# A Trainium2 kernel of two mixed layers: column halves between stages, other banks for one FFN block, block-diagonal tiles made earlier

## The chip, the cores and the metric

The kernel runs on one core of a Trainium2 chip. Its time is the device time of one execution in microseconds (us). A core has five engines that run their own instruction streams in order and meet at semaphores: TensorE (PE in the profile; PEld is its weight load), VectorE (DVE), ScalarE (ACT), GpSimd (POOL) and SyncE (SP). Matrix products land in PSUM, in eight banks of 128 x 512 float32; everything else is in SBUF or in the device memory.

## What is computed

256 tokens of width 1024 pass two layers in float32. Layer 0 has a gMLP mixer and a dense SwiGLU FFN, layer 1 an mLSTM mixer and eight SwiGLU experts, of which each token takes two. Each layer ends with a gated per-layer embedding (PLE).

```
for i in range(2):
    h = rms_norm(x, norm_mix[i])
    x = x + (gmlp_mixer(h, ...) if i == 0 else mlstm_mixer(h, ...))
    h = rms_norm(x, norm_ffn[i])
    x = x + (swiglu(h, fd_w_gate, fd_w_up, fd_w_down) if i == 0 else moe_swiglu(h, ...))
    g = sigmoid(rms_norm(x, norm_ple[i]) @ ple_w_gate[i])
    x = x + g * (p[i] @ ple_w_proj[i])
return rms_norm(x, norm_final)
# swiglu(h) = (silu(h @ w_gate) * (h @ w_up)) @ w_down, inner width 2816
# mlstm: xm, z = h @ w_in; xc = silu(conv(xm)); q, k, v are block-diagonal products (blocks of 4) of xc, xc, xm
```

## The kernel before

Weights are read as float32 in units of 8 KB a partition through a ring of slots (seven until late in the kernel) filled by SyncE's queue. A float32 product is made of three faster ones: ScalarE rounds each unit to a high part (`weights_hi`, `split_hi`, L677, three buffers in turn), VectorE takes the low part (`weights_lo`, `split_lo`, L1027), and TensorE runs three matmuls for each product (`mm3`, L1639 to L1641: high by high, high by low, low by high). A split is two operations, one for each half of a unit. `unit_used` counts the units that TensorE is through with; it frees slots and high buffers. The 256 tokens stand in two row tiles (NT = 2) of 128, the width of 1024 in two column halves of 512 (CW), one PSUM bank each; a row tile's output is two banks, so a stage's output sits in four.

The program of each engine is written out by hand, in the order in which it runs. The stages are: gMLP input (units `U_GIN`) and output (`U_GOUT`, eight groups of features, one unit each, each gated by VectorE ahead of its unit), dense FFN (`U_FFN`, 11 blocks of 256 inner features: two units for gate and up and one for the down projection, which runs two blocks later), PLE of layer 0 (`U_PLE0`, one unit that projects the embedding and four of the gate), mLSTM (`U_MIN`, `U_MOUT`), experts (`U_MOE`), PLE of layer 1.

Between two stages stands a joint. VectorE adds the four finished banks to x (`x_res`, `add_to_x`, L1118; in the PLE it first multiplies by the sigmoid, L1263 and L1265); `turn` (L1672) has TensorE transpose x in 16 pieces into banks 4 to 7, two pieces of 128 features in each, waiting for all of x; ScalarE writes the high part of the turned x out of each bank (`hT_hi`, `turn_hi`, L692), VectorE the low part (`hT_lo`, `turn_lo`, L1088). `normalise` (L687 on ScalarE, L1048 to L1052 and a Newton iteration at L1033 to L1037 on VectorE) makes the norm's `rstd`, which is applied to the products.

In the FFN, gate and up of every block go to banks 0 and 1 (one for each row tile, gate left, up right). ScalarE applies SiLU (L775), VectorE multiplies (`hidden`, L1240), and before the next block TensorE waits for that (`hid_ready`), as the banks are read by it; TensorE then transposes the hidden tile (L1851), and the down projection adds up in banks 4 to 7. In the mLSTM, xm gets its convolution on VectorE (`xc_and_z`, L1306) and a SiLU on ScalarE (L834). q, k and v come from products with block-diagonal 128 x 128 tiles (`blockdiag`, `project`, L1893) that GpSimd spreads out of the folded weights `qkv_w` (L640). It makes 32, in room for 16, once the mLSTM's `rstd` is there, and each further eight when `bd_used` says that a set is used up. `qkv_w` is folded by VectorE during the FFN's block 7 (`folds_ready`).

## Time and profile before

| what | value |
|---|---|
| median of 3 runs (lowest to highest) | 1441.15 us (1441.02 to 1442.3) |
| the profiled execution, and its span | 1441.97 us, 1440.2 us |
| TensorE busy | 1399.4 us, 97% of the span |
| VectorE, ScalarE, GpSimd busy | 1151.4, 889.2, 59.4 us |
| granted TensorE clock, mean | 0.991 of full speed |

The span is the time from the first to the last instruction that the profile of that execution shows. Busy times overlap. The bracket behind a row of a timeline is the time that the engine was idle before the row's first instruction, and what ended it.

### The profile page before, as it was taken

To read this page: it belongs to the slowest core of one execution; us is meant where nothing else is said; L and a number is where in the kernel's file an instruction comes from. 1 tells how busy PE (TensorE), PEld (TensorE's weight loads), DVE (VectorE), ACT (ScalarE), POOL (GpSimd) and SP (SyncE) were. 2 spreads that over 40 slices of the span, in tenths; PEclk is the share of its full clock that TensorE was granted. 3 is DMA by queue.
4 is the path that set the end of the run, shared out by engine and by line. 5 is a ranking of instruction groups with operands and counts; after the bars stand their busy time and mean duration, and the time that the engine had idled before them with its cause. 6 is when DMAs were issued, how large, how long until landed. Compare 5 with 4: busy or idle time off the path is not lost.

```text
span 1440.2 us, 18660 instructions
## 1 busy us (share of the span) xinstructions
PE 1399.4 (97%) x7233; PEld 1186.8 (82%) x7233; DVE 1151.4 (80%) x1448; ACT 889.2 (62%) x1099; POOL 59.4 (4%) x89
## 2 busy tenths in 40 slices
PE   8999999999899999999999999999999999999996
PEld 7897778888699987888888888888888888888875
DVE  6676755655786578789999998998989999989886
ACT  5344434434644445477777777777777777777763
POOL 2200300000041000010000000000000000000000
PEclk9999999999999999999999999999999999999998
DMA  9744775555433324669999999999999999999931
GB/s 352 250 163 147 241 281 177 193 185 176 146 131 107 115 88 139 263 249 406 384 356 374 353 358 384 355 359 365 363 368 361 358 372 358 346 380 360 362 124 44
DMA packets 142426, 392.20 MB, mean 272 GB/s; under 512 B 13217, under 2 KB 40289, under 8 KB 142081
## 3 DMA queue, kind: packets, MB, share of 16 engines
q1 hardware_dynamic: 138096, 377.01, 72.0%
q0 software_dynamic: 3504, 12.13, 2.6%
q10 hardware_dynamic: 736, 1.84, 0.4%
q8 instruction: 58, 0.95, 0.3%
q14 instruction: 32, 0.25, 0.1%
HBM read 383.60 MB, written 7.34 MB: 271 GB/s over the span
## 4 chain that ended last, share of the span: by engine, by line
PE 89%; DVE 8%; ACT 2%; issue 1%; DMA 0%; DVEq 0%; ACTq 0%
PE bank L1639 27%; PE bank L1640 26%; PE bank L1641 26%; DVE weights_lo L1027 3%; PE bank L2123 1%; PE bank L1906 1%; DVE hT_lo L1088 1%; PE bank L1981 1%; PE bank L2082 1%; PE bank L2083 1%; PE bank L1893 1%; PE bank L1672 1%; PE bank L1792 0%; PE bank L1896 0%; PE bank L2149 0%
## 5 line engine op out<-in xcount | busy, mean ns | idle before, releaser
L1027 DVE TENSOR_TENSOR weights_lo<-raw_weights,weights_hi 128x1024 fp32r<-128x1024 f32 x708 | 827.7, 1224 | 90.5 <-ACT weights_hi L677 87.5
L677 ACT CAST weights_hi<-raw_weights 128x1024 fp32r<-128x1024 f32 x708 | 705.4, 1054 | 193.3 <-PE bank L1641 186.9
L1639 PE MATMUL bank<-weights_hi,gathered_hi 128*128 128x512 f32 (+1 forms) x784 | 290.1, 370 | 0.4 <-DVE weights_lo L1027 0.4
L1640 PE MATMUL bank<-weights_hi,gathered_lo 128*128 128x512 f32 (+1 forms) x784 | 288.9, 368 | 0.0
L1641 PE MATMUL bank<-weights_lo,gathered_hi 128*128 128x512 f32 (+1 forms) x784 | 288.4, 368 | 0.0
L1639 PEld LDWEIGHTS bank<-weights_hi,gathered_hi 128*128 128x128 f32 x784 | 147.6, 188 | 26.3 <-DVE weights_lo L1027 1.0
L1641 PEld LDWEIGHTS bank<-weights_lo,gathered_hi 128*128 128x128 f32 x784 | 147.4, 188 | 25.2
L1640 PEld LDWEIGHTS bank<-weights_hi,gathered_lo 128*128 128x128 f32 x784 | 147.6, 188 | 24.8
L1639 PE MATMUL bank<-weights_hi,expert_hiddenT_hi 128*128 128x512 f32 x352 | 141.1, 401 | 0.0
L1641 PE MATMUL bank<-weights_lo,expert_hiddenT_hi 128*128 128x512 f32 x352 | 139.1, 395 | 0.0
L1640 PE MATMUL bank<-weights_hi,expert_hiddenT_lo 128*128 128x512 f32 x352 | 139.1, 395 | 0.0
L1639 PE MATMUL bank<-weights_hi,hT_hi 128*128 128x512 f32 x304 | 120.0, 395 | 7.9 <-DVE hT_lo L1088 3.2
L1641 PE MATMUL bank<-weights_lo,hT_hi 128*128 128x512 f32 x304 | 118.7, 390 | 0.0
L1640 PE MATMUL bank<-weights_hi,hT_lo 128*128 128x512 f32 x304 | 118.6, 390 | 0.0
L1639 PE MATMUL bank<-hT_hi,weights_hi 128*128 128x256 f32 x384 | 110.7, 288 | 2.8 <-DVE weights_lo L1027 1.4
L1640 PE MATMUL bank<-hT_hi,weights_lo 128*128 128x256 f32 x384 | 108.6, 283 | 0.0
L1641 PE MATMUL bank<-hT_lo,weights_hi 128*128 128x256 f32 x384 | 108.6, 283 | 0.0
L1641 PEld LDWEIGHTS bank<-weights_lo,expert_hiddenT_hi 128*128 128x128 f32 x352 | 66.1, 188 | 15.9
L1640 PEld LDWEIGHTS bank<-weights_hi,expert_hiddenT_lo 128*128 128x128 f32 x352 | 66.2, 188 | 14.5
L1639 PEld LDWEIGHTS bank<-weights_hi,expert_hiddenT_hi 128*128 128x128 f32 x352 | 66.2, 188 | 14.5
L1639 PEld LDWEIGHTS bank<-hT_hi,weights_hi 128*128 128x128 f32 x384 | 73.6, 192 | 3.9 <-issue 3.4
L1639 PEld LDWEIGHTS bank<-weights_hi,hT_hi 128*128 128x128 f32 x304 | 57.3, 189 | 22.5 <-issue 4.4
(309 smaller groups left out, 1618.6 us busy)
## 6 DMA issues: line engine op xcount, KB each, us to landing
raw_weights<-in_fe_w_down SPq DMA_DIRECT2D x176, 512.0 KB, 5.1
raw_weights<-in_fe_w_gate SPq DMA_DIRECT2D x128, 512.0 KB, 5.1
raw_weights<-in_fe_w_up SPq DMA_DIRECT2D x128, 512.0 KB, 5.0
raw_weights<-in_fe_w_gate SPq DMA_DIRECT2D x48, 384.0 KB, 4.1
raw_weights<-in_fe_w_up SPq DMA_DIRECT2D x48, 384.0 KB, 4.1
raw_weights<-in_ga_w_in SPq DMA_DIRECT2D x32, 512.0 KB, 9.8
raw_weights<-in_mb_w_in SPq DMA_DIRECT2D x32, 512.0 KB, 4.2
raw_weights<-in_fd_w_gate SPq DMA_DIRECT2D x22, 512.0 KB, 3.7
```

The costliest lines, as they stand in the source:

```text
L677: a.copy(whi[:, u % HIS, half], raw[:, slot_of(u), half]).then_inc(hi_ready, 1)
L1027: d.tensor_tensor(wlo[:, slot_of(u), half], raw[:, slot_of(u), half], whi[:, u % HIS, half].bitcast(F32), ALU.subtract).then_inc(lo_ready, 1)
L1088: ins = d.scalar_tensor_tensor(out=hTl[:, kk, :], in0=ps[4 + kp][:, T * k:T * (k + 1)], scalar=vec_b[:, g0 + kk:g0 + kk + 1], in1=hTh[:, k ...
L1639: m.matmul(o, sh, mh, start=start, stop=False, **kw)
L1640: m.matmul(o, sl, mh, start=False, stop=False, **kw)
L1641: return m.matmul(o, sh, ml, start=False, stop=stop, **kw)
L1672: ins = m.transpose(ps[4 + k // 2][:, (k % 2) * T + t * P:(k % 2) * T + (t + 1) * P], x[:, t, k * P:(k + 1) * P], ident[:])
L1893: ins = m.matmul(bank[:, k * T:(k + 1) * T], bd, xc(4 * i + cc)[:, 0, :], start=True, stop=True)
L1906: ins = m.matmul(ps[7][:, t * 2 * H:(t + 1) * 2 * H], src[:, f0 + t * P:f0 + (t + 1) * P], w_gate[:, j * KI + c, :], start=c == 0 and j == ...
L1981: ins = m.matmul(ps[2 + t][:, 0:DH + 1], pw[:, c0:c0 + P], vh[:, s, :], start=n == 0, stop=n == len(srcs) - 1)
L2082: m.matmul(ps[b0 + h][:], pickT[:, t, :], yh[:, h * CW:(h + 1) * CW], start=True, stop=False)
L2083: m.matmul(ps[b0 + h][:], pickT[:, t, :], yl[:, h * CW:(h + 1) * CW], start=False, stop=True).then_inc(e_back, 1)
```

## The change

It has four parts.

1. At four joints (gMLP output to FFN, FFN to PLE, PLE to mLSTM, mLSTM output to experts) the last two units of the stage before run together in `last_two`: the left column half of both units, then the right half of both. Between the right halves of the first and of the second unit `turn_half(r, 0)` transposes the left half of x (eight transposes); `turn_half(r, 1)` stands inside the first work of the next stage. VectorE's and ScalarE's programs are put in halves to match (`turn_lo_pair`, `turn_hi_pair`), with weight splits between them.
2. Gate and up of FFN block 1 go to banks 4 and 5 (`gu_bank`), so that TensorE waits for the first hidden tile only before block 2.
3. GpSimd makes all 32 block-diagonal tiles in one go, in two areas (`blockdiag_a`, `blockdiag_b`), as soon as `qkv_w` is folded, without waiting for `rstd` or `bd_used`.
4. The first gating output unit runs one row tile after the other, and the wait for the eighth scaled u tile (`u_scaled`) stands before the second one instead of before the unit.

Around these: the router logits go to bank 3, the gain of the experts' input is applied within `normalise`, and the turn of the second embedding moves behind the mLSTM's unit 5. The core of the diff ("..." marks what is left out):

```diff
-        blockdiag = at("blockdiag", O_XN, [P, 2, 2, 4, P])
+        blockdiag_a = at("blockdiag_a", O_LENT + 24 * KB, [P, 2, 2, 4, P])
+        blockdiag_b = at("blockdiag_b", O_LENT + 8 * KB, [P, 2, 2, 4, P])
+        def blocks(i, j):
+            return (blockdiag_a, blockdiag_b)[i // 2][:, i % 2, j]
...
+        TURN_BANKS = {XR_GMLP: (4, 5, 6, 7), XR_FFN: (4, 5, 6, 7), XR_PLE0: (4, 6, 5, 7), XR_MLSTM: (4, 6, 5, 7),
+                      XR_MOE: (5, 6, 7, 4), XR_PLE1: (4, 5, 6, 7)}
+        def gu_bank(b):
+            return 4 if b == 1 else 0
...
-            pool.wait_ge(rstd_ready, XR_MLSTM + 1)
             for i in range(KI // 4):
-                if i >= 2:
-                    pool.wait_ge(bd_used, i - 1)
                 for j, w in enumerate((qkv_w[:, 0], qkv_w[:, 2])):
-                    o = blockdiag[:, i % 2, j, :, :].rearrange("p c (m d) -> p c m d", d=QB)
+                    o = blocks(i, j).rearrange("p c (m d) -> p c m d", d=QB)
...
+                        else:
+                            act.wait_ge(hid_ready, NT * b)
...
+                            a.activation(sg[:, t, :], ps[gu_bank(b) + t][:, 0:FB], ACT.Silu, scale=rstd[:, t:t + 1]).then_inc(silu_done, 1)
                         split_hi(un + 2)
...
+            add_to_x(0, 0, U_FFN, 0)
             split_lo(U_FFN + 1)
-            add_to_x(0, 0, U_FFN)
-            turn_lo(XR_FFN, 2 * KD, 1)
+            turn_lo_pair(XR_FFN, 2 * KD, 1, 0)
+            turn_lo_pair(XR_FFN, 2 * KD, 1, 1)
+            add_to_x(0, 0, U_FFN, 1)
             split_lo(U_FFN + 2)
+            turn_lo_pair(XR_FFN, 2 * KD, 1, 2)
+            turn_lo_pair(XR_FFN, 2 * KD, 1, 3)
+            split_lo(U_FFN + 3)
             normalise(XR_FFN)
-            split_lo(U_FFN + 3)
             def fold_gate(j, dst):
...
-            add_to_x(4, 1, U_PLE0)
+            add_to_x(4, 1, U_PLE0, 0)
+            turn_lo_pair(XR_PLE0, 4 * KD, 2, 0)
+            turn_lo_pair(XR_PLE0, 4 * KD, 2, 1)
+            add_to_x(4, 1, U_PLE0, 1)
...
             newton3 = newton[:].rearrange("p (t h) -> p t h", t=NT)
             def mlstm():
-                turn_lo(XR_MLSTM, KD, 3)
                 split_lo(U_MIN + 2)
+                turn_lo_pair(XR_MLSTM, KD, 3, 2)
+                turn_lo_pair(XR_MLSTM, KD, 3, 3)
                 normalise(XR_MLSTM)
...
+            def turn_half(r, h):
+                pe.wait_ge(x_ready, 4 * r - 2 + 2 * h)
+                for kp in (2 * h, 2 * h + 1):
+                    for k in (2 * kp, 2 * kp + 1):
+                        for t in range(NT):
+                            ins = m.transpose(ps[TURN_BANKS[r][kp]][:, (k % 2) * T + t * P:(k % 2) * T + (t + 1) * P],
+                                              x[:, t, k * P:(k + 1) * P], ident[:])
+                    ins.then_inc(turned, 1)
...
                 ins.then_inc(unit_used, 1)
+            def last_two(u0, sh, sl, b0, input_ready, r):
+                for h in range(2):
+                    for n in range(2):
+                        u = u0 + n
+                        if h == 0:
+                            input_ready(n)
+                            pe.wait_ge(lo_ready, 2 * u + 2)
+                        for t in range(NT):
+                            for kk in range(2):
+                                w0 = kk * D + h * CW
+                                ins = mm3(ps[b0 + 2 * t + h][:], sh(n, kk, t), sl(n, kk, t), hi(u)[:, w0:w0 + CW],
+                                          lo(u)[:, w0:w0 + CW], start=False, stop=n == 1 and kk == 1)
+                            if n == 1 and (h, t) != (1, 1):
+                                ins.then_inc(sums, 1)
+                        if h == 1:
+                            ins.then_inc(unit_used, 1)
+                            if n == 0:
...
-            for g in range(G):
+            for g in range(G - 2):
                 pe.wait_ge(gated_lo, g + 1)
+                if g == 0:
+                    pe.wait_ge(lo_ready, 2 * U_GOUT + 2)
+                    for t in range(NT):
+                        if t == 1:
+                            pe.wait_ge(u_scaled, 8)
+                        for kk in range(2):
+                            for h in range(2):
+                                w0 = kk * D + h * CW
+                                ins = mm3(ps[2 * t + h][:], ghi[:, t, kk, :], glo[:, kk, t * P:(t + 1) * P],
+                                          hi(U_GOUT)[:, w0:w0 + CW], lo(U_GOUT)[:, w0:w0 + CW], start=kk == 0, stop=False)
+                    ins.then_inc(unit_used, 1)
+                    mix(4)
...
                 if g + 4 < G:
                     mix(g + 4)
+            last_two(U_GOUT + G - 2, lambda n, kk, t: ghi[:, t, 2 * (G - 2 + n) + kk, :],
...
-                turn(XR_FFN)
-                for b in range(NB + 2):
+                for b in range(NB + 1):
                     if b < NB:
-                        if b:
+                        if b == 2:
+                            pe.wait_ge(hid_ready, NT)
+                        elif b > 2:
...
-                                    ins = mm3(ps[t][:], hTh[:, k, t * P:(t + 1) * P], hTl[:, k, t * P:(t + 1) * P],
+                                    ins = mm3(ps[gu_bank(b) + t][:], hTh[:, k, t * P:(t + 1) * P], hTl[:, k, t * P:(t + 1) * P],
                                               hi(u)[:, kk * CW:(kk + 1) * CW], lo(u)[:, kk * CW:(kk + 1) * CW],
                                               start=k == 0, stop=k == 7)
+                                if b == 0 and hf == 0 and t == 0:
+                                    turn_half(XR_FFN, 1)
...
+                    if 2 <= b < NB:
                         pe.wait_ge(hidT_lo, b - 1)
                         rows_out(U_FFN + down_pos[b - 2], lambda kk, t: hidTh[:, b % 2, kk, t * P:(t + 1) * P],
-                                 lambda kk, t: hidTl[:, b % 2, kk, t * P:(t + 1) * P], 4, b == 2, b == NB + 1)
+                                 lambda kk, t: hidTl[:, b % 2, kk, t * P:(t + 1) * P], 4, b == 2, False)
                     if b == NB - 2:
                         turn_embedding(0)
+                assert down_pos[NB - 1] == down_pos[NB - 2] + 1
+                last_two(U_FFN + down_pos[NB - 2], lambda n, kk, t: hidTh[:, (NB + n) % 2, kk, t * P:(t + 1) * P],
+                         lambda n, kk, t: hidTl[:, (NB + n) % 2, kk, t * P:(t + 1) * P], 4,
+                         lambda n: pe.wait_ge(hidT_lo, NB - 1 + n), XR_PLE0)
             dense_ffn()
             def ple(l, r, base_unit, nth):
-                turn(r)
-                for i in range(KD // 2):
+                if l:
+                    turn(r)
+                for i in range(KD // 2 if l else KD // 2 - 2):
                     rows_out(base_unit + 1 + i, lambda kk, t: hTh[:, 2 * i + kk, t * P:(t + 1) * P],
                              lambda kk, t: hTl[:, 2 * i + kk, t * P:(t + 1) * P], 4, i == 0, i == KD // 2 - 1,
-                             (lambda b: pe.wait_ge(h_ready, (KD // 2) * nth + b + 1)) if i == 0 else None)
+                             (lambda b: pe.wait_ge(h_ready, (KD // 2) * nth + b + 1)) if i == 0 else None, by_halves=l == 0)
+                if l == 0:
+                    last_two(base_unit + KD // 2 - 1, lambda n, kk, t: hTh[:, KD - 4 + 2 * n + kk, t * P:(t + 1) * P],
+                             lambda n, kk, t: hTl[:, KD - 4 + 2 * n + kk, t * P:(t + 1) * P], 4, lambda n: None, XR_MLSTM)
             rows_out(U_PLE0, lambda kk, t: pTh[:, kk, t * P:(t + 1) * P], lambda kk, t: pTl[:, kk, t * P:(t + 1) * P],
-                     0, True, True)
...
+                        if i == 0 and hf == 0:
+                            features_out(U_MIN, 0, (0, 1), 3, True, range(0, 2))
+                            turn_half(XR_MLSTM, 1)
+                            features_out(U_MIN, 0, (0, 1), 3, True, range(2, 4))
+                            continue
                         features_out(U_MIN + 2 * i, hf, (2 * (i % 2), 2 * (i % 2) + 1), 3, i == 0)
```

TensorE at the end of the FFN, where the last two down projections run (names: `bank4` to `bank7` are left and right half of row tile 0, then of row tile 1; `hiddenT` the transposed hidden tile). Before, the end of unit 9 and the first matmul of unit 10:

```order
L1640 MATMUL bank6<-weights_hi_51,hiddenT_lo_148 128x512
L1641 MATMUL bank6<-weights_lo_50,hiddenT_hi_147 128x512
L1639 MATMUL bank7<-weights_hi_51,hiddenT_hi_147 128x512
L1640 MATMUL bank7<-weights_hi_51,hiddenT_lo_148 128x512
L1641 MATMUL bank7<-weights_lo_50,hiddenT_hi_147 128x512
L1639 MATMUL bank4<-weights_hi_51,hiddenT_hi_147 128x512 [waits lo_ready,hidT_lo]
```

In the changed kernel, the end of the left half of unit 9 and what follows:

```order
L1676 MATMUL bank6<-weights_lo_50,hiddenT_hi_148 128x512
L1674 MATMUL bank6<-weights_hi_51,hiddenT_hi_148 128x512
L1675 MATMUL bank6<-weights_hi_51,hiddenT_lo_149 128x512
L1676 MATMUL bank6<-weights_lo_50,hiddenT_hi_148 128x512
L1674 MATMUL bank4<-weights_hi_51,hiddenT_hi_148 128x512 [waits lo_ready,hidT_lo]
L1675 MATMUL bank4<-weights_hi_51,hiddenT_lo_149 128x512
```

The wait for the low part of unit 10 and for the last hidden tile moved from behind both halves of unit 9 to behind its left half.

VectorE between the PLE and the mLSTM (`ple_gate` and `x_res` are the adds of the PLE, `hT_lo` the low part of the turned x, read from `bank4` to `bank7`; the last row begins the normalising). Before, from the last add on:

```order
L1263 TENSOR_TENSOR ple_gate_152<-ple_gate_152,bank3 128x512 [waits ple_sig]
L1265 TENSOR_TENSOR x_res_52<-x_res_52,ple_gate_152 128x512 [waits dve_step]
L1088 SCALAR_TENSOR_TENSOR hT_lo_55<-bank4,vec_b_65,hT_hi_54 128x256 [waits hi_turned]
L1088 SCALAR_TENSOR_TENSOR hT_lo_55<-bank4,vec_b_65,hT_hi_54 128x256
L1088 SCALAR_TENSOR_TENSOR hT_lo_55<-bank5,vec_b_65,hT_hi_54 128x256 [waits hi_turned]
L1088 SCALAR_TENSOR_TENSOR hT_lo_55<-bank5,vec_b_65,hT_hi_54 128x256
L1088 SCALAR_TENSOR_TENSOR hT_lo_55<-bank6,vec_b_65,hT_hi_54 128x256 [waits hi_turned]
L1088 SCALAR_TENSOR_TENSOR hT_lo_55<-bank6,vec_b_65,hT_hi_54 128x256
L1088 SCALAR_TENSOR_TENSOR hT_lo_55<-bank7,vec_b_65,hT_hi_54 128x256 [waits hi_turned]
L1088 SCALAR_TENSOR_TENSOR hT_lo_55<-bank7,vec_b_65,hT_hi_54 128x256
L1027 TENSOR_TENSOR weights_lo_50<-raw_weights_49,weights_hi_51 128x1024 [waits hi_ready] x2
L1048 ISA x_normed_53,sum_squares_70<-x_res_52 128x1024 [waits x_ready]
```

In the changed kernel, the rows up to the same place:

```order
L1114 SCALAR_TENSOR_TENSOR hT_lo_55<-bank6,vec_b_65,hT_hi_54 128x256 [waits hi_turned]
L1114 SCALAR_TENSOR_TENSOR hT_lo_55<-bank6,vec_b_65,hT_hi_54 128x256
L1297 TENSOR_TENSOR ple_gate_153<-ple_gate_153,bank1 128x512 [waits ple_sig]
L1299 TENSOR_TENSOR x_res_52<-x_res_52,ple_gate_153 128x512 [waits dve_step]
L1297 TENSOR_TENSOR ple_gate_153<-ple_gate_153,bank3 128x512 [waits ple_sig]
L1299 TENSOR_TENSOR x_res_52<-x_res_52,ple_gate_153 128x512 [waits dve_step]
L1053 TENSOR_TENSOR weights_lo_50<-raw_weights_49,weights_hi_51 128x1024 [waits hi_ready] x2
L1114 SCALAR_TENSOR_TENSOR hT_lo_55<-bank5,vec_b_65,hT_hi_54 128x256 [waits hi_turned]
L1114 SCALAR_TENSOR_TENSOR hT_lo_55<-bank5,vec_b_65,hT_hi_54 128x256
L1114 SCALAR_TENSOR_TENSOR hT_lo_55<-bank7,vec_b_65,hT_hi_54 128x256 [waits hi_turned]
L1114 SCALAR_TENSOR_TENSOR hT_lo_55<-bank7,vec_b_65,hT_hi_54 128x256
L1074 ISA x_normed_53,sum_squares_70<-x_res_52 128x1024 [waits x_ready]
```

Two of the four banks of low parts moved ahead of the last two adds, and the weight split moved from behind the low parts to between the adds and the other two banks.

GpSimd around the block-diagonal tiles (the row ahead zeroes the experts' token slots). Before:

```order
L628 DMA tokens_by_slot<-zeros 128x1024 x7
L640 TENSOR_TENSOR blockdiag<-qkv_w,own_block 128x128 [waits rstd_ready,folds_ready,mlstm_in]
L640 TENSOR_TENSOR blockdiag<-qkv_w,own_block 128x128 x15
L640 TENSOR_TENSOR blockdiag<-qkv_w,own_block 128x128 [waits bd_used]
L640 TENSOR_TENSOR blockdiag<-qkv_w,own_block 128x128 x7
L640 TENSOR_TENSOR blockdiag<-qkv_w,own_block 128x128 [waits bd_used]
```

In the changed kernel:

```order
L639 DMA tokens_by_slot<-zeros 128x1024 x7
L648 TENSOR_TENSOR blockdiag_a<-qkv_w,own_block 128x128 [waits folds_ready,mlstm_in]
L648 TENSOR_TENSOR blockdiag_a<-qkv_w,own_block 128x128 x15
L648 TENSOR_TENSOR blockdiag_b<-qkv_w,own_block 128x128 x16
L654 DMA p_tok_155<-in_p 128x2x256 [waits num_mm]
```

The waits for `rstd` and for `bd_used` are gone, and the 32 tiles stand in one piece.

## Rows read from the trace of the kernel before

**Rows 1.** The page: its head, and busy time of each engine.

```profile
span 1440.2 us, 18660 instructions
...
PE 1399.4 (97%) x7233; PEld 1186.8 (82%) x7233; DVE 1151.4 (80%) x1448; ACT 889.2 (62%) x1099; POOL 59.4 (4%) x89
```

**Rows 2.** Waits of TensorE: line, releaser, us in total, times, longest.

```profile
PE bank L1639 <- DVE hT_lo L1088: 4.5, 4, 1.3
...
PE bank L1639 <- DVE hidden L1240: 2.5, 2, 1.5
```

**Rows 3.** Timeline of TensorE, gMLP output and FFN start: start, us, instruction.

```profile
110.95 0.50 PE L1639 MATMUL bank<-weights_hi,gated_hi 128*128 128x512 f32 x1 [1.38 <-DVE uT L1073]
...
149.08 0.50 PE L1639 MATMUL bank<-weights_hi,gated_hi 128*128 128x512 f32 x1 [0.63 <-DVE gated_lo L1183]
...
163.69 0.47 PE L1639 MATMUL bank<-weights_hi,hT_hi 128*128 128x512 f32 x1 [1.28 <-DVE hT_lo L1088]
...
176.30 0.50 PE L1639 MATMUL bank<-weights_hi,hT_hi 128*128 128x512 f32 x1 [1.48 <-DVE hidden L1240]
...
188.96 0.50 PE L1639 MATMUL bank<-weights_hi,hT_hi 128*128 128x512 f32 x1 [1.04 <-DVE hidden L1240]
```

**Rows 4.** Timeline of VectorE: low part of the last gated group.

```profile
151.04 0.69 DVE L1183 TENSOR_TENSOR gated_lo<-gmlp_prod,gated_hi 128x512 fp32r<-128x512 f32 x1 [0.69 <-ACT gated_hi L726]
```

**Rows 5.** Timeline of ScalarE: the first SiLU of the FFN.

```profile
171.60 1.28 ACT L775 ACT_TABLE_LOAD   x1 [2.98 <-DVE rstd L1037]
174.86 0.84 ACT L775 ACTIVATE silu_gate<-bank,rstd 128x256 f32<-128x256 f32 x2 [1.98 <-PE bank L1641]
```

**Rows 6.** Timelines of VectorE and TensorE in FFN block 7.

```profile
269.65 2.36 DVE L1027 TENSOR_TENSOR weights_lo<-raw_weights,weights_hi 128x1024 fp32r<-128x1024 f32 x2 [0.42 <-ACT weights_hi L677]
...
273.67 0.39 PE L1639 MATMUL bank<-weights_hi,hT_hi 128*128 128x512 f32 x1
```

**Rows 7.** Timeline of TensorE: first matmul of the last down unit.

```profile
347.86 0.40 PE L1639 MATMUL bank<-weights_hi,hiddenT_hi 128*128 128x512 f32 x1
```

**Rows 8.** Timeline of VectorE: splits at the FFN's end.

```profile
344.02 4.63 DVE L1027 TENSOR_TENSOR weights_lo<-raw_weights,weights_hi 128x1024 fp32r<-128x1024 f32 x4 [0.25 <-ACT weights_hi L677]
```

**Rows 9.** Timeline of TensorE: PLE, mLSTM input, first block-diagonal projection.

```profile
362.25 0.47 PE L1639 MATMUL bank<-weights_hi,hT_hi 128*128 128x512 f32 x1 [1.28 <-DVE hT_lo L1088]
...
369.08 0.50 PE L1639 MATMUL bank<-weights_hi,hT_hi 128*128 128x512 f32 x1 [1.11 <-DVE weights_lo L1027]
...
385.30 0.39 PE L1641 MATMUL bank<-weights_lo,hT_hi 128*128 128x512 f32 x1
387.92 1.97 PE L1672 MATMUL bank<-ident,x_res 128*128 128x128 f32 x16 [2.23 <-DVE x_res L1265]
391.16 0.36 PE L1639 MATMUL bank<-hT_hi,weights_hi 128*128 128x256 f32 x1 [1.28 <-DVE hT_lo L1088]
...
416.27 0.89 PE L1893 MATMUL bank<-xc_and_z,blockdiag 128*128 128x256 f32 x3 [1.34 <-ACT xc_and_z L834]
```

**Rows 10.** Timeline of VectorE at the start of the mLSTM.

```profile
390.14 3.23 DVE L1088 SCALAR_TENSOR_TENSOR hT_lo<-bank,vec_b,hT_hi 128x256 fp32r<-128x256 f32 x8 [2.28 <-ACT hT_hi L692]
...
395.55 1.22 DVE L1048 CUSTOM_DVE_ANT_0 x_normed<-x_res 128x1024 f32<-128x1024 f32 x1
...
399.54 5.46 DVE L1027 TENSOR_TENSOR weights_lo<-raw_weights,weights_hi 128x1024 fp32r<-128x1024 f32 x4
...
406.71 2.75 DVE L1027 TENSOR_TENSOR weights_lo<-raw_weights,weights_hi 128x1024 fp32r<-128x1024 f32 x2
```

**Rows 11.** GpSimd's tiles: ns min/median/max, first and last start; busy us, mean ns.

```profile
L640 POOL TENSOR_TENSOR blockdiag<-qkv_w,own_block x32: 390/575/1383, 399.1 to 446.8; 128x128 f32<-128x128 f32 x32
...
L640 POOL TENSOR_TENSOR blockdiag<-qkv_w,own_block 128x128 f32<-128x128 f32 x32 | 22.7, 743 | 251.5 <-DVE rstd L1037 225.9 <-PE bank L1906 25.6
```

**Rows 12.** Timeline of TensorE: the router.

```profile
604.90 4.22 PE L2038 MATMUL bank<-router,hT_full 128*128 128x8 f32 x32 [0.37 <-ACT hT_full L908]
```

**Rows 13.** A stretch of all engines: busy us by engine, granted clock, DMA share, GB/s.

```profile
607.90:618.10 10.20, 10.20 (x34) 8.58 (x34) 7.57 (x26) 6.70 (x9) 0.00 (x0) 0.50 0.12 48
```

194 lines of the change are left out of this document (109 added, 85 removed).

## The prediction

> **What bounds the kernel now.** I read the page first: TensorE is busy in 97% of the span of 1440.2 us [rows 1], so what is left to win lies in the few per cent in which it waits, and in work taken off it; this change takes none off (6591 rows of TensorE become 6589). Next came the table of TensorE's waits. Its longest named entries are waits for VectorE: the low parts of the turned hidden state, four times, and the hidden tile of the dense FFN, twice [rows 2]. Then I read TensorE's timeline around each of them to see which wait ends last and what was done just before.
>
> A stall costs more than the idle time in its bracket. In the gate units of the per-layer embedding the matmuls start 0.23 us apart: 72 of them run from 369.08 to 385.30 [rows 9]. A record there lasts 0.39, because ends are modelled; idle time is counted from that end. So a stall loses its idle time plus 0.16 us.
>
> **The change part by part.** Times below are those of the trace of before.
>
> *The first gating output unit.* At 110.95 TensorE waits 1.38 for the last scaled u tile [rows 3]. In the changed order the first row tile's twelve matmuls (2.8 us) run ahead of the wait, so it vanishes: 1.54.
>
> *Joint gMLP to FFN.* Before, all adds, 16 transposes, high and low parts follow each other while TensorE has little else; it waits 1.28 at 163.69 [rows 3]. With halves, the first half is added, turned and split while the second half's 24 matmuls (5.5 us) run. That removes 1.44. The pair needs the gated tile of the last group earlier than before: its low part ends at 151.73 [rows 4]; unit 6 starts at 149.08 [rows 3] and its first half lasts 12 matmuls, until about 151.9. It fits by 0.2 us, so I count no wait; if it misses by more, the price is what it misses by.
>
> *FFN blocks 1 and 2.* Block 1 writes banks 4 and 5, so TensorE no longer waits for the hidden tile of block 0 (1.48 at 176.30), and by block 2 that tile is long done (1.04 at 188.96) [rows 3]: 1.64 and 1.20. Something new is late next: the second unit of block 1. Its high part stands on ScalarE behind the first SiLU, and that behind the norm's rstd, which VectorE now makes after one more weight split. Counted from the FFN's first matmul: 12 matmuls and 8 transposes 3.8, high and low parts of the second half 2.3, a unit's split 2.4, normalising under 4.0 [rows 10], table load 1.28 and SiLU 0.84 [rows 5], the first half's high and low parts about 2.2, in all 16.8. TensorE needs it after 72 matmuls and 8 transposes, at 17.5. It fits by under 1 us; I count nothing.
>
> So the start of the FFN gives 1.54 + 1.44 + 1.64 + 1.20 = **5.8**.
>
> *End of the FFN.* Here the halves cost. Before, the units of the last two blocks' down projections ran one after the other; the second was first needed at 347.86 [rows 7]. Now its left half is due after 12 matmuls instead of 24, 2.8 us earlier, at 345.06. VectorE makes the four pieces from 344.02 to 348.65 [rows 8]: two for the last unit's weights are done at 346.4. TensorE stands there for **1.4**, a new stall. Nothing before it on VectorE shrinks, so there is no reason for less; it could be up to 2.8 if it needed all of them. Behind the stall stand the pair's remaining 36 matmuls and so VectorE's adds, which all come 1.4 later; that is in the sum.
>
> *Joints FFN to embedding and embedding to mLSTM.* TensorE waits 1.28 at 362.25 and 1.11 at 369.08, then 2.23 at 387.92 (transposes behind the last add) and 1.28 at 391.16 [rows 9]. All four have their work moved under matmuls: 1.44 + 1.27 + 2.39 + 1.44 = 6.5; less the new stall, TensorE reaches the mLSTM's first block-diagonal projection 5.1 earlier. But at 416.27 it already waits 1.34 there, for the convolution on ScalarE [rows 9]. What decides is how much earlier VectorE's chain ends. That chain begins at the last matmul of the embedding (385.30): last adds, low parts from 390.14, normalising from 395.55, four splits from 399.54, two more from 406.71, convolution [rows 10]. Three things move it. The last matmul comes 1.3 earlier (1.44 + 1.27 - 1.4) but has 8 transposes (1.1) ahead of it: 0.2. Two low parts out of four are made before the last adds (1.6), and a unit's split (2.4) lies in the idle time of 2.28 in which VectorE now waits for the high parts [rows 10], while ScalarE, which must square and then make the second half's high parts, gives 0.7 of it back: 3.3. Third, the block-diagonal tiles are gone from this place. GpSimd made 16 of them from 399.13 on [rows 11], and in that time four splits took 5.46 and two took 2.75 [rows 10], where the same work takes 4.63 and 2.36 undisturbed [rows 6, 8]: 1.2. Together **4.7**, less than TensorE's 5.1, so the wait at the projection stays, at about 1.7.
>
> *The block-diagonal tiles in the FFN.* The 32 operations (22.7 us by 0.39 to 1.38 each [rows 11]) now run from about 273 on, beside blocks 7 to 9. At the rate seen above VectorE's splits there would lose 18%, 0.4 per unit. The split ready at 272.01 is needed at 273.67 or, its second half, 1.4 later [rows 6]: slack of 1.7 to 2.8. Cost nothing; if the cover were gone, 0.4 for each of six units, 2.4. What stands behind the tiles on GpSimd's queue, two small loads, waits for the mLSTM anyway. ScalarE's new wait ahead of each SiLU is for the hidden tile of the block before, made while TensorE runs the next block; nothing. The first unit of each pair frees its slot of the ring 12 matmuls later; the ring has seven slots, so its load has some six units, over 30 us, to spare.
>
> By a rule of the Trainium skill, "SBUF — State Buffer", section "Who interferes with whom", the VectorE and GpSimd ports are an exclusive lock, so that the second to issue is blocked for the whole instruction. By it a split could wait out a whole tile; the trace's splits of 1.37 instead of 1.16 next to tiles show less. What it would give is the rival "lock".
>
> *Joint mLSTM to MoE.* The wait is 0.37 at 604.90 [rows 12], behind a chain of router work on VectorE that halves shorten little: **0.3**. Its pair stands as the gMLP's does, and I count no wait there.
>
> *Interrupted matmuls.* Transposes now break two streams where none stood: after a break the first record is 0.47 to 0.50 where others are 0.40 [rows 3, 7]. Two breaks on the path cost **0.2**; above, 0.3 at each of four, 1.2.
>
> Sum: 5.8 + 4.7 + 0.3 - 0.2 = **10.6 us**. The profiled execution took 1441.97, the span being 1440.2; that gives 1431.4. It was 0.8 slower than the median of the three runs, 1441.15, so I forecast **1430.5**.
>
> **The rivals.** *Late second units.* The pairs ask for a unit half a unit early. At the FFN's end that costs 1.4; if the margin of 0.2 at the gMLP's end and the like one at the mLSTM's are not there, each costs up to 2.8: 1433 to 1436. For it: the thin margins. Against it: VectorE reaches these joints with idle time before its gated tiles, 0.69 [rows 4]. Chance 0.17.
>
> *Block 1's banks do nothing.* If rstd comes 1 us later than I count, the wait for the hidden tile comes back as one for block 1's second unit: 2.84 not gained, 1433.3. For it: ten steps in a row on two engines. Chance 0.08.
>
> *Lock.* Four VectorE operations follow each SiLU in a block; if each waited out the longest tile, 4 x 1.38 = 5.5 less the slack of 2.8 is 2.7 a block, 5.4 over the two blocks: 1435.9. Chance 0.06, since the splits beside tiles at 399.54 lost only 0.2 each. The section of the Trainium skill named above is where this could come from; the trace agrees that the two engines slow each other, not by how much.
>
> *Clock.* In the 10.2 us from 607.90 TensorE ran at a granted clock of 0.50, that is its lower level, 1.2 GHz, right after 32 narrow router matmuls [rows 12, 13]. The change moves the turn ahead of them. Were the stretch to go, about a third of it (17 of its 34 instructions are wide), 3.3, would be won: 1427. Chance 0.06.
>
> *Slower.* Each pair holds a buffer longer: the first unit is released 12 matmuls later, 2.8 us, and with three high-part buffers the split of the third unit behind it, and so the next stage's first units, come 2.8 later. Were both this and a late second unit paid in full at all four joints, 8 x 2.8 = 22.4, less the 1.4 counted, the time would be 1451. It passes no change when it exceeds 10.6, at 3.0 per joint. Against it: behind each joint the next stage's first unit has 12 to 24 matmuls of cover. Chance 0.03.
>
> **How the numbers follow.** My sum has chance 0.60, with its own range of 1428.5 to 1434 (the breaks, the convolution's 4.7 against 5.1 plus the wait of 1.5, the new stall up to 2.8). The range over the cases runs from 1427 (clock) to 1436 (lock, late units). A measurement tells this kernel from no change at 0.2%, 2.9 us. All but the slower rival and a mixture of several losses are faster than 1438.3: faster 0.94, same 0.03, slower 0.03.
>
> **What would show it.** In the trace after: no wait at the first gating unit, at the FFN's start, before blocks 1 and 2, at the embedding's first unit or the mLSTM's first unit; a wait of about 1.4 for a weight split inside the FFN's last pair; a wait of 1.5 to 2 still at the first projection; GpSimd's 32 tiles together beside FFN blocks 7 to 9, with TensorE not pausing; the half-rate stretch at the MoE's start as before. I am wrong if the pairs at the gMLP's or mLSTM's end wait for their second unit, if TensorE waits in the middle of FFN block 1, or if the projection still starts at its old distance from the embedding's last matmul.

## The result, and the profile after

The changed kernel took 1427.22 us (median of 4 runs, 1424.72 to 1429.07) against 1441.19 before: 0.9899 of it, 95% interval 0.9883 to 0.9914. In a second series it was 0.9909 (0.9896 to 0.9922), 1427.34 against 1440.75. The forecast was 1430.5; 0.9899 of 1441.15 is 1426.6, just under the lower end of my range. The gain is some 13 to 14 us where my sum had 10.6.

First the page and the table of TensorE's waits of the profile after (line, releaser, us in total, times, longest):

```profile
span 1423.0 us, 18669 instructions
...
PE 1388.8 (98%) x7233; PEld 1179.0 (83%) x7233; DVE 1149.8 (81%) x1448; ACT 888.6 (62%) x1099; POOL 52.7 (4%) x89
```

```profile
PE bank L1674 <- DVE weights_lo L1053: 4.1, 5, 1.4
...
PE bank L1674 <- DVE hT_lo L1114: 1.9, 2, 1.3
...
PE bank L2140 <- DVE chosen L1497: 1.1, 1, 1.1
PE bank L1981 <- ACT xc_and_z L858: 0.8, 1, 0.8
PE bank L1674 <- DVE mixed_lo L1446: 0.7, 1, 0.7
```

Of [rows 2] the entry for the hidden tile is gone, and that for the low part of the turned x went from four waits to two. TensorE is busy 10.6 us less with the same 7233 instructions of which the work is made up: those that are left ran faster. That is the first sign of the clock. TensorE's timeline at the places of the prediction (start, us, instruction, idle before it):

```profile
338.81 0.47 PE L1674 MATMUL bank<-weights_hi,hiddenT_hi 128*128 128x512 f32 x1 [1.30 <-DVE weights_lo L1053]
...
378.02 0.36 PE L1674 MATMUL bank<-hT_hi,weights_hi 128*128 128x256 f32 x1 [0.57 <-DVE hT_lo L1114]
...
403.80 1.10 PE L1981 MATMUL bank<-xc_and_z,blockdiag_a 128*128 128x256 f32 x4 [0.77 <-ACT xc_and_z L858]
...
579.51 0.50 PE L1674 MATMUL bank<-weights_hi,mixed_hi 128*128 128x512 f32 x1 [0.67 <-DVE mixed_lo L1446]
...
597.34 0.39 PE L2140 MATMUL bank<-chosen,tri_strict 128*128 128x8 f32 x2 [1.07 <-DVE chosen L1497]
```

The waits at the first gating output unit, at the FFN's start and before its blocks 1 and 2 [rows 3] have no row any more. At the FFN's end stands the new stall, 1.30 idle. At the first unit of the mLSTM 0.57 is left of 1.28 and at the first projection 0.77 of 1.34 [rows 9]. At the mLSTM's end and at the choice of experts two waits are new.

VectorE's chain at the mLSTM's start, in the profile after:

```profile
388.88 4.62 DVE L1053 TENSOR_TENSOR weights_lo<-raw_weights,weights_hi 128x1024 fp32r<-128x1024 f32 x4
...
395.21 2.35 DVE L1053 TENSOR_TENSOR weights_lo<-raw_weights,weights_hi 128x1024 fp32r<-128x1024 f32 x2
397.48 5.08 DVE L1340 SCALAR_TENSOR_TENSOR xc_and_z<-xm_padded,vec_a,xc_and_z 128x256 f32<-128x256 f32 x12
```

The convolution behind them, in the kernel before:

```profile
409.39 5.65 DVE L1306 SCALAR_TENSOR_TENSOR xc_and_z<-xm_padded,vec_a,xc_and_z 128x256 f32<-128x256 f32 x12
```

Four splits 5.46 to 4.62, two 2.75 to 2.35 [rows 10], the convolution 5.65 to 5.08: 1.8 us less without GpSimd beside them.

Last, the stretch of all engines around 600 in the profile after (busy us by engine, granted clock, DMA share, GB/s):

```profile
597.30:599.80 2.50, 2.46 (x16) 2.24 (x17) 2.32 (x10) 1.33 (x2) 0.00 (x0) 1.00 0.00 0
599.80:603.40 3.60, 3.60 (x13) 2.92 (x12) 2.75 (x4) 3.56 (x6) 0.00 (x0) 0.53 0.00 0
603.40:608.00 4.60, 4.60 (x37) 4.33 (x36) 1.38 (x3) 2.58 (x5) 0.00 (x0) 1.00 0.70 232
```

Where the kernel before ran 10.2 us at half the clock [rows 13], this one ran 3.4.

### The profile page after: what moved, and what is told of

Same layout as the page of the kernel before. It is cut to its first block, busy times and chain, and to the rows that moved or that the text cites. A ratio compares the mean times of both kernels' runs of the same rounds, so it can differ in the third digit from the quotient of the medians.

```text
span 1423.0 us, 18669 instructions
## 1 busy us (share of the span) xinstructions
PE 1388.8 (98%) x7233; PEld 1179.0 (83%) x7233; DVE 1149.8 (81%) x1448; ACT 888.6 (62%) x1099; POOL 52.7 (4%) x89
## 4 chain that ended last, share of the span: by engine, by line
PE 86%; DVE 10%; ACT 2%; issue 1%; DMA 0%; DVEq 0%; ACTq 0%
PE bank L1674 26%; PE bank L1675 26%; PE bank L1676 26%; DVE weights_lo L1053 4%; PE bank L2219 1%; PE bank L1994 1%; PE bank L2074 1%; ACT weights_hi L685 1%; PE bank L1981 1%; PE bank L1855 1%; PE bank L1984 1%; PE bank L2178 0%; PE bank L2179 0%; DVE hT_lo L1114 0%; PE bank L2245 0%
## 5 line engine op out<-in xcount | busy, mean ns | idle before, releaser
L1675 PEld LDWEIGHTS bank<-hT_hi,weights_lo 128*128 128x128 f32 x384 | 73.6, 192 | 0.2
## 6 DMA issues: line engine op xcount, KB each, us to landing
raw_weights<-in_ga_w_in SPq DMA_DIRECT2D x32, 512.0 KB, 10.6
```

Of the source, the lines that this page charges most:

```text
L1675: m.matmul(o, sl, mh, start=False, stop=False, **kw)
```

## Experiments

Two theories: **C**, that the gain beyond the sum is TensorE's clock, and **W**, that the waits cost more than I took. Each row is a kernel: median of its runs, ratio to the kernel before in the same series with its 95% interval, and the median of the mean granted clocks of its runs.

| run | us | ratio (interval) | clock |
|---|---|---|---|
| before_again | 1440.71 | 1.0001 (0.9992 to 1.0010) | 0.989 |
| after_again | 1427.34 | 0.9909 (0.9896 to 0.9922) | 0.993 |
| joint4_back | 1428.96 | 0.9920 (0.9907 to 0.9933) | 0.991 |
| early_split | 1425.43 | 0.9890 (0.9877 to 0.9903) | 0.995 |
| bank_back | 1433.63 | 0.9948 (0.9935 to 0.9962) | 0.993 |
| tiles_late | 1440.26 | 0.9992 (0.9979 to 1.0006) | 0.986 |
| gate_back | 1428.33 | 0.9920 (0.9906 to 0.9934) | 0.995 |
| narrow16 | 1429.61 | 0.9930 (0.9916 to 0.9944) | 0.993 |
| tiles_late_fill | 1430.58 | 0.9927 (0.9914 to 0.9941) | 0.993 |
| tiles_only | 1440.23 | 0.9998 (0.9989 to 1.0006) | 0.990 |
| fill | 1425.66 | 0.9894 (0.9879 to 0.9908) | 0.994 |
| busy | 1423.12 | 0.9875 (0.9860 to 0.9889) | 0.996 |
| joint4_fill3 | 1425.46 | 0.9901 (0.9886 to 0.9917) | 0.995 |
| joint4_wide8 | 1429.47 | 0.9925 (0.9912 to 0.9937) | 0.992 |
| chosen_fill4 | 1427.39 | 0.9907 (0.9890 to 0.9923) | 0.992 |
| busy_old_joint | 1426.27 | 0.9898 (0.9881 to 0.9915) | 0.993 |

**Both kernels again.** No edit.

> The kernel before, unchanged, to see how its clock and its start vary. Theory C (clock): of the 14 us gained, some 4 beyond my sum are time that TensorE spent at its lower clock level in the kernel before (3.4 us from 553, 10.2 from 608, 6.8 from 1400) and did not in the profile after (3.5 us from 600). Then the kernel before shows these stretches again in a second profile, its mean granted clock stays near 0.991 and its runs near 1441. Rival W (waits): the stretches come and go by chance in both kernels, and the extra gain is in the waits, which cost more than I took; then the clock of this kernel varies from run to run as that of the changed one does (0.991 to 0.996), and its time with it, by about 4 us.

> The changed kernel, unchanged. C: runs spread over 1424 to 1429 and follow their mean granted clock, about 0.9 us per 0.001; at a clock of 0.991 the time is about 1429 to 1430.5, close to my forecast. W: at a clock of 0.991 it stays near 1427, and the gain at equal clock is 14. In both the stall for a weight split inside the FFN's last pair is 1.3 again.

Both kernels vary with their clock. 82 runs of the kernel before lie between 0.986 and 0.993, the 9 of the changed one between 0.991 and 0.996. Lines with a common slope fitted through both, time over clock, fall by 0.65 us per 0.001 and stand 11.2 us apart (95%: 0.6 either way). That is the gain at equal clock. The medians of the clock, 0.990 and 0.993, differ by 0.003, 2.0 us. Together 13.2 of the 13.4 between the medians of all these runs (1440.76 and 1427.34). So C holds for the larger part of what I missed. W's part is 0.6, no more than its interval. C was wrong in one detail: the kernel before isn't fixed near 0.991. In its second profile the stretch at the router lasted longer still, with others at 387 and 479 and none at 553 or 1400:

```profile
605.10:619.80 14.70, 14.70 (x57) 12.89 (x57) 8.98 (x35) 8.45 (x12) 0.00 (x0) 0.54 0.21 82
```

The traces say where the time went. The spans of the first two profiles differ by 17.2, and five stages make that up: 1.4 until the last matmul of the first unit (16.03 and 14.66), 6.4 from there to the FFN's first down projection, 4.7 from there to the first block-diagonal projection [rows 9], 3.2 from the mLSTM's first output matmul to the experts' first matmul, and 1.5 behind that, where the kernel before had a stretch of 6.8 us at the lower clock, from 1400. The core of the mLSTM takes the same in both. The FFN's first down projection, before and after:

```profile
200.34 0.48 PE L1639 MATMUL bank<-weights_hi,hiddenT_hi 128*128 128x512 f32 x1
```

```profile
192.61 0.48 PE L1674 MATMUL bank<-weights_hi,hiddenT_hi 128*128 128x512 f32 x1
```

The stage from the mLSTM's first output matmul to the experts' first matmul, before and after:

```profile
552.60:622.10 69.50, 69.13 (x327) 57.49 (x327) 52.44 (x114) 32.79 (x45) 0.00 (x0) 0.90 0.55 201
```

```profile
540.10:606.40 66.30, 64.57 (x326) 53.45 (x327) 52.51 (x114) 32.60 (x45) 0.00 (x0) 0.97 0.58 213
```

The second profiles give 69.6 and 66.3 for it. For the three stages of 6.4, 4.7 and 3.2 my sum had 5.8, 4.7 and 0.3: most of the excess stands in the last one, where the clock differs.

**The old joint ahead of the experts.** The changed kernel with the mLSTM's last units, the turn, the adds and the normalising at that joint as before:

```diff
-                last_two(U_MOUT + H - 2, ...)
...
-                turn_half(XR_MOE, 1)
+                turn(XR_MOE)
```

> The changed kernel with the joint from the mLSTM to the experts as before: no halves there, whole turn ahead of the router. By my sum it is 0.3 slower than the changed kernel. C with the change as its cause: the half-rate stretch of about 10 us at the router comes back, its clock falls to about 0.992, and it is 3 to 4 slower, 1430 to 1431. If the stretches come by chance: between 0.3 slower and 1 faster than the changed kernel at the same clock, since the changed kernel shows new waits of 0.67 and 1.07 there for 0.37 before.

1.6 slower, with the clock at 0.991; on its own line it is, at a clock of 0.992, at 1428.5, as the changed kernel is on its line (1428.5). By this fit the halves of this joint win nothing at equal clock and 1.6 through the clock. Its router, the stretch around it, and the stage as above:

```profile
590.87 5.01 PE L2136 MATMUL bank<-router,hT_full 128*128 128x8 f32 x32 [0.37 <-ACT hT_full L932]
595.74 0.78 PE L1679 MATMUL bank<-weights_hi,pT_hi 128*128 128x512 f32 x1
```

```profile
592.60:603.90 11.30, 11.30 (x43) 9.94 (x43) 8.49 (x32) 6.90 (x10) 0.00 (x0) 0.55 0.23 91
```

```profile
540.10:608.10 68.00, 67.63 (x327) 56.63 (x327) 52.48 (x114) 32.73 (x45) 0.00 (x0) 0.92 0.56 205
```

The clock was at its lower level for 10.2 us here, 593.0 to 603.3; the next expectation takes it for 8.3.

**What lets the clock down there.** Two kernels on top of joint4_back, with needless wide matmuls:

```diff
                 turn(XR_MOE)
+                for _ in range(3):
+                    m.matmul(ps[1][:], pTh1[:, 0, 0:P], hi(U_PROJ1)[:, 0:CW], start=True, stop=True)
```

(joint4_fill3), and the same matmul behind every fourth router matmul, seven in all (joint4_wide8).

> The kernel with the old joint ahead of the experts (joint4_back), with 3 needless wide matmuls (0.7 us, result overwritten) between the turn and the router, where TensorE waits 0.37. If that wait lets the clock down: the stretches at the router shrink from 8.3 us to 3.4, the clock rises to 0.993, 1 faster than joint4_back, 1428. If it is the narrow run: stretches as they were, 0.2 slower.

> The same kernel with 7 needless wide matmuls (1.6 us) among the router's 32 narrow ones, one behind each four. If the narrow run lets the clock down: the stretches shrink to 3.4 or go, and though 1.6 is added it is no more than 0.5 slower than joint4_back. If it is the wait: stretches as they were, 1.6 slower, 1430.5.

With the three the router no longer waits, and the router's surroundings and the whole stage run at full clock:

```profile
591.42 0.94 PE L2133 MATMUL bank<-weights_hi,pT_hi 128*128 128x512 f32 x3
592.21 3.63 PE L2138 MATMUL bank<-router,hT_full 128*128 128x8 f32 x32
```

```profile
589.60:606.00 16.40, 15.49 (x112) 13.83 (x110) 13.16 (x43) 12.29 (x20) 0.00 (x0) 1.00 0.57 219
```

```profile
541.20:606.20 65.00, 63.86 (x330) 53.08 (x330) 52.45 (x114) 32.81 (x46) 0.00 (x0) 1.00 0.60 219
```

It does more work and its median is 3.5 us lower than joint4_back's (intervals of the two overlap by a little; one of its five runs was at a clock of 0.990 and at 1429.3 all the same). In joint4_wide8 the wait of 0.37 stayed, and the long stretch went there too; one of 3.4 us at 601 remained. With its seven matmuls of 1.6 us the kernel was 0.5 slower than joint4_back. So both the wait and the narrow run behind it had a part, and these runs do not say which is the larger; the wait is the cheaper to fill.

Sixteen small matmuls of another shape, 128 columns instead of the router's 8, ahead of the router in the changed kernel:

```diff
+                for _ in range(16):
+                    m.matmul(ps[1][:, 0:P], ident[:], ones[:], start=True, stop=True)
```

> The changed kernel with 16 needless 128x128 matmuls between the second half's turn and the router's 32 narrow ones (their result is overwritten). They take 16 x 0.109 = 1.75. Theory: the half-rate stretch at the router follows the run of narrow matmuls, 16 transposes and 32 router matmuls before, 8 and 32 after; with 56 in a row the long stretch comes back: the mean clock falls by about 0.003 to 0.990, and the kernel is 1.75 + 2 to 3 slower, 4 to 5 in all. Rival: the stretch does not depend on it; 1.75 slower, with the clock of the changed kernel.

They took 3.6 (two passes each, which I had not counted), the kernel lost 2.3, and its clock stayed at 0.993, with one stretch of 3.4 us at 605. These matmuls do not bring the long stretch back. Of the router's own the run says nothing, and early_split, below, has a stretch that begins right behind them.

**The tiles.** GpSimd waits for `rstd` again (tiles_late), and then the same with TensorE kept busy (tiles_late_fill):

```diff
+            pool.wait_ge(rstd_ready, XR_MLSTM + 1)
             for i in range(KI // 4):
```

```diff
+                    if i == 0:
+                        for _ in range(14):
+                            m.matmul(ps[4][:], hTh[:, 0, 0:P], hTh[:, 0:2, :].rearrange('p k t -> p (k t)'), start=True, stop=True)
                     pe.wait_ge(bd_ready, i + 1)
```

> The changed kernel, with GpSimd waiting for the mLSTM's rstd again before it makes the 32 tiles (both areas kept, so no wait for used tiles). By my sum the splits and the convolution chain at the mLSTM's start slow down again and the first projection comes 1.2 later: 1.2 slower. Rival: the tiles were never in the way of the chain, and the time is that of the changed kernel within 0.4 at the same clock.

> The kernel with late tiles (1440.3, clock 0.986; it waits 3.64 idle at the first projection and then runs 17 us at the lower clock level), with 14 needless 128x512 matmuls (3.2 us, result overwritten) ahead of that wait, so that TensorE is busy while it waits. Theory C (a wait of TensorE brings a stretch at the lower clock level behind it): the stretch shrinks or goes, the clock rises to 0.990 or more and the kernel gets faster by 5 or more though it does more: 1433 to 1435. Rival (the stretch comes from the small matmuls of the projection, or from the late tiles themselves): the time stays at 1440, the clock at 0.986.

The late tiles took back all of the gain. The wait at the projection is 3.64 instead of 0.77, as all 32 tiles stand beside the chain (16 in the kernel before) and the convolution takes 6.54; and behind it TensorE runs 17 us at half clock. From the first projection to the first output matmul it takes 145.5 where the profile after has 136.3. Late tiles, the wait and the stretch:

```profile
406.70 1.24 PE L1982 MATMUL bank<-xc_and_z,blockdiag_a 128*128 128x256 f32 x4 [3.64 <-ACT xc_and_z L859]
```

```profile
403.00:407.00 4.00, 0.36 (x3) 0.30 (x3) 2.43 (x5) 1.50 (x2) 4.00 (x10) 1.00 0.67 231
407.00:424.50 17.50, 17.50 (x79) 17.00 (x78) 8.81 (x12) 6.47 (x10) 2.21 (x4) 0.52 0.02 8
```

The same place with the 14 needless matmuls:

```profile
404.33 3.36 PE L1971 MATMUL bank<-hT_hi 128*128 128x512 f32 x14
408.14 1.10 PE L1985 MATMUL bank<-xc_and_z,blockdiag_a 128*128 128x256 f32 x4 [0.44 <-ACT xc_and_z L859]
```

```profile
408.00:424.50 16.50, 16.36 (x133) 16.19 (x134) 12.55 (x20) 7.41 (x11) 2.64 (x5) 1.00 0.18 61
```

The chain is as late as it was (298.6 from the first gating output matmul to the projection, in both), the stretch at half clock is gone, and the kernel is 9.7 us faster for doing more: intervals 0.9979 to 1.0006 and 0.9914 to 0.9941. A wait of TensorE's is thus shown to cost more than its length here, by the clock behind it. By the Trainium skill, "TensorE: Matmul & The Clock Gate", section "HAM oscillation — how this bites in real kernels", matmuls in bursts with waits between them fall back to the lower clock and start slowly each time; the trace of tiles_late agrees, with 17 us at the lower level behind its wait of 3.64.

The early tiles alone, in the kernel before:

> The kernel before with nothing but the early block-diagonal tiles in two areas. By my sum the chain of splits and convolution ends 1.2 earlier and the wait of 1.34 at the first projection all but goes: 1.2 faster than before, 1439.5. Rival (its worth in the changed kernel, where taking it back cost 2.9 in the wait and some 13 in all, belongs to it): 4 or more faster.

```diff
-            pool.wait_ge(rstd_ready, XR_MLSTM + 1)
             for i in range(KI // 4):
-                if i >= 2:
-                    pool.wait_ge(bd_used, i - 1)
```

The chain was quicker: from the first gating output matmul to the projection it is 303.9 (109.61 to 413.54) for 305.3 in the profile before [rows 3, 9], and the wait there is gone. That is 1.4 in the trace. In time the kernel can't be told from the kernel before; 1.2 lies just in its interval, the rival's 4 outside.

**The other parts taken back.**

```diff
-            return 4 if b == 1 else 0
+            return 0
```

> The changed kernel with FFN block 1 back in banks 0 and 1 and the hidden-tile wait before every block. By my sum the two waits of 1.48 and 1.04 idle come back: 2.84 slower than the changed kernel at the same clock. Rival: with rstd now later (one more split ahead of it) the first wait is longer than it was before, 3 to 4 us, and 4 or more is lost.

6.3 slower, at the same clock: the rival was right in the loss, though not in the wait, which it put at 3 to 4. The wait is 2.66 where it was 1.48 [rows 3], since `rstd` is later, the second one 1.04 as before, and a stretch at the lower clock follows the first at once:

```profile
174.71 0.50 PE L1674 MATMUL bank<-weights_hi,hT_hi 128*128 128x512 f32 x1 [2.66 <-DVE hidden L1264]
```

```profile
175.30:178.70 3.40, 3.40 (x10) 2.62 (x9) 3.40 (x4) 2.50 (x3) 0.00 (x0) 0.51 1.04 408
```

```diff
                     for t in range(NT):
-                        if t == 1:
-                            pe.wait_ge(u_scaled, 8)
```

(gate_back; the wait stands before the loop instead)

> The changed kernel with the wait for the eighth scaled u tile before the first gating output unit again. By my sum 1.54 slower at the same clock (idle 1.38 and 0.16). If a stall also slows the first matmul behind it, 1.65.

The first gating output matmul comes 1.6 later than in the profile after (109.59 for 108.04, from starts that differ by 0.1), as summed; in time 1.0, at a clock 0.002 higher.

**The new stall taken away.** In block 11 ScalarE and VectorE split the next unit ahead of the hidden tile:

```diff
+                    if b == NB:
+                        split_hi(base_unit + down_pos[b - 2] + 2)
                     if 1 <= b <= NB:
                         act.wait_ge(hid_turned, b)
```

> The changed kernel with the split of the FFN's last down unit moved ahead of the last hidden tile on ScalarE and VectorE (the buffer of its high part is free some 6 us before). The stall of 1.3 (1.47 with its surroundings) in the last pair goes; 1.5 faster than the changed kernel at the same clock. Rival: the unit behind it (the embedding's) becomes late in turn and half of it comes back, 0.7 faster.

The wait is gone from the trace, nothing behind it became late, and the median is 1.9 lower. Its router, and the stretch behind it:

```profile
590.33 3.64 PE L2138 MATMUL bank<-router,hT_full 128*128 128x8 f32 x32
```

```profile
588.00:594.00 6.00, 6.00 (x48) 5.64 (x48) 5.36 (x16) 3.51 (x6) 0.00 (x0) 1.00 1.03 408
594.00:597.40 3.40, 3.40 (x11) 2.35 (x10) 3.16 (x12) 1.62 (x2) 0.00 (x0) 0.50 0.37 148
```

The router's narrow matmuls end at 593.97 and the lower clock begins there, with no idle time of TensorE's in the 6 us before. So a stretch can begin without a wait ahead of it.

**More work against the waits.** On top of early_split, a quarter of an embedding's projection moved ahead of the choice of experts (fill), and to that needless matmuls ahead of six other waits (busy):

```diff
                 project_embedding(1)
+                project_embedding(2)
                 pe.wait_ge(chosen_ready, 1)
...
+                        for _ in range(10):
+                            m.matmul(ps[2][:], hTh[:, 0, 0:P], hTh[:, 0:2, :].rearrange('p k t -> p (k t)'), start=True, stop=True)
                         pe.wait_ge(z_copied, 8)
```

> The kernel with the early split, and a quarter of the second embedding's projection (6 wide matmuls, 1.4 us) moved ahead of the wait for the chosen experts (1.07 idle in the changed kernel). That wait goes: 1.2 faster than the kernel with the early split at the same clock, about 1424.3; if C holds, the half-rate stretch at 600 goes too, for another 1. Rival: the slots come later and the wait reappears at the picking, no gain.

> The kernel of the run named fill, with needless matmuls (results overwritten) put ahead of six waits that stay: 3 wide ones at the first projection, 5 at the scan, 10 at the mLSTM's output, 9, 5 and 5 narrow ones at the last expert's and the last embedding's waits. They do no useful work and are sized to end before the wait does. C: the mean clock rises by 0.001 to 0.003 and the kernel is 1 to 2 faster than fill. Rival: no change, or slower by what overshoots, up to 1.

fill won nothing over early_split. busy, at a clock of 0.996, is 2.5 faster than fill (the ends of the two intervals overlap) and the fastest of all: 0.9875 of the kernel before. It is the changed kernel with one split and a quarter of a projection moved and 37 needless matmuls.

Two more, the first with 4 needless matmuls ahead of the choice of experts in the changed kernel, the second with the fillings of busy and 3 such matmuls there, on the old joint with its own 3:

> The changed kernel with 4 needless wide matmuls (0.9 us, result overwritten) ahead of the wait for the chosen experts (1.07 idle). If the stretch of 3.4 us at 600 hangs on that wait: it goes, the clock rises by 0.001, and the kernel is 1 faster, 1426.3. Rival: the stretch stays and the time is that of the changed kernel, 1427.3.

> The kernel with the old joint ahead of the experts and 3 needless matmuls before the router (1425.5), with the early split (1.5 to 1.9) and the needless matmuls of the run named busy, and 3 more at the wait for the chosen experts. If the parts add up: 1.5 for the split and 1 to 2.5 for the clock, 1421.5 to 1423, as fast as busy (1423.1) or faster, so that halves at that joint are worth nothing. Rival: the halves are worth what they won, 1.6, and it is at 1424.5.

chosen_fill4 won nothing: the stretch of 3.4 us did not go, it only stands earlier, from 597.0 to 600.4, and there are others at 525, 542 and 1385. So that stretch does not hang on the wait of 1.07. busy_old_joint, at 1426.3 with a clock of 0.993, adds up neither way in time. In the traces of busy and busy_old_joint the stage from the mLSTM's first output matmul to the experts' first runs at full clock; halves, then the old joint:

```profile
540.60:606.00 65.40, 63.29 (x327) 52.42 (x327) 52.74 (x115) 33.35 (x47) 0.00 (x0) 1.00 0.61 220
```

```profile
541.50:606.50 65.00, 64.61 (x333) 53.69 (x333) 52.42 (x114) 32.83 (x46) 0.00 (x0) 1.00 0.60 219
```

In these two profiles, with the clock kept up, the halves at that joint win nothing.

## Why the prediction was wrong

**The step that failed** is the constant clock. I made the sum as if TensorE's clock stayed as it was ("the half-rate stretch at the MoE's start as before") and priced its going as a rival with chance 0.06 at 1427. It did shrink, from 10.2 and 13.7 us in two profiles to 3.4 in two, the stage around it took 3.2 less where my sum had 0.3, and the mean clock of the runs rose from 0.990 to 0.993: 2.0 us by the fit. The mechanism that I gave for it, the 32 narrow matmuls, is part of it at most: wide matmuls among them took the long stretch away, but so did three in the short wait ahead of them (joint4_wide8, joint4_fill3), and the changed kernel has no wait there.

The sum itself is short by 0.6 at equal clock (11.2 for 10.6), and its terms came out so:

- First gating unit, 1.54: 1.6 by gate_back's trace. Right.
- FFN blocks 1 and 2, 2.84: the waits are gone and the second unit of block 1 is in time. Taken back in the changed kernel it costs 6.3, since the split that now stands ahead of `rstd` makes the old wait longer. Right as a step from before, too small as the worth of the part.
- The start of the FFN in all, 5.8: 6.4. Each removed stall was worth 0.1 more than idle time and 0.16, see the last term.
- FFN end, a new stall of 1.4: 1.30 idle and 0.16, and early_split shows its cause. Right.
- mLSTM start, 4.7: 4.7 by the two profiles. The sum came out, its parts did not. The tiles' part was mis-sized, 1.2 from the splits, 1.8 with the convolution, which I left out; so the other two parts gave about 0.5 less than the 3.5 that I took. TensorE came 4.2 earlier, not 5.1, as 0.57 at the mLSTM's first unit and 0.17 at its transposes were left, where I had said none. So the wait at the projection is 0.77 (I said 1.7).
- mLSTM to MoE, 0.3: nothing at equal clock. The wait at 579.51 is new; "I count no wait there" missed 0.67. That at 597.34 stands behind the router, and the old joint has one of 0.81 there too when it runs at full clock (joint4_fill3).
- Interrupted matmuls, -0.2: the breaks cost nothing that the trace shows. From the last matmul ahead of eight transposes to the second one behind them it takes 1.33 (154.33 to 155.66), which is their pace without a break, 0.23 and 0.11. Behind a stall the second matmul starts 0.34 after the first (110.95 and 111.29 in the profile before) instead of 0.23, so each stall removed gave 0.1 that the sum lacked.

Of the rivals, late second units came true at one place (0.67), the mLSTM's end, which was one of my signs of being wrong; lock came true in part, without cost: one split beside the tiles took 3.37, hidden by the FFN's slack as counted. Block 1's banks and the slower rival did not happen.

Open: where a stretch begins differs from run to run, and no run here separates how much of the rise from 0.990 to 0.993 belongs to each removed wait. joint4_back puts 0.002 of it at the joint ahead of the experts. Nor does an equal mean clock mean an equal cost: the fit has 0.65 us per 0.001, while tiles_late and tiles_late_fill differ by 9.7 us at 0.007.

## What to carry to other kernels

On an engine that is busy 97% of the time, price a removed wait at its length and add, as a case of weight, the clock behind it: look in a stage table for stretches at the lower level that stand behind waits. Profile the kernel twice before taking such stretches as given. Where a wait can't be removed, needless matmuls in it may be worth more than the wait; and take a part back out of the finished kernel, since its worth there (13 us for the tiles, which then stood beside the chain all at once) is not its worth alone (none that could be measured in time).

## What was not expected of the hardware

A wait of TensorE's as short as 0.37 us, with the router's narrow matmuls behind it, stood ahead of 10.2 us at the lower clock, and filling it with 0.7 us of needless matmuls left none there; 3.64 stood ahead of 17. In early_split 3.4 us began behind the narrow matmuls with no wait ahead.

GpSimd held VectorE off for the rest of a run of tiles. The two engines side by side in the profile after, GpSimd's second 16 tiles and the split that began among them:

```profile
275.36 5.78 POOL L648 TENSOR_TENSOR blockdiag_b<-qkv_w,own_block 128x128 f32<-128x128 f32 x16
```

```profile
278.85 3.37 DVE L1053 TENSOR_TENSOR weights_lo<-raw_weights,weights_hi 128x1024 fp32r<-128x1024 f32 x1 [0.42 <-ACT weights_hi L685]
```

The tiles end at 281.14 and the split at 282.22, that is 1.1 later, about a whole split of 1.22. By the Trainium skill, "SBUF — State Buffer", section "Who interferes with whom", the port is a lock for a whole instruction; here the split was held off for several of them (0.40 each). At the mLSTM's start of the kernel before [rows 10, 11] both engines were slowed instead, the tiles up to 1.38 and the splits to 1.45.
